# Attention steps of both blocks in another order, and experts' outputs added straight into x, in a four-layer transformer kernel

**Trace summary.** How to read it: one execution, slowest core, us unless ns; L and a number is a source line. 1 busy time by engine, 2 the same in 40 slices (tenths; PEclk the granted TensorE clock), 3 DMA queues, 4 the chain that set the end, 5 groups by cost and what they waited for, 6 DMA issues and landing times.

```text
span 2009.4 us, 26993 instructions
## 1 busy us (share of the span) xinstructions
PE 1880.9 (94%) x9005; PEld 1526.7 (76%) x9005; DVE 1461.6 (73%) x1683; ACT 1119.5 (56%) x1361; POOL 359.6 (18%) x291
## 2 busy tenths in 40 slices
PE   6889999979999998899989879999999999999996
PEld 5667886857888676688877668888888888888885
DVE  5547874464886576544467758888888989898997
ACT  5644444553444454344345437767676767676774
POOL 2722212442310463200035400000000000000000
PEclk9899999989999998899999899999999999999998
DMA  8328994416897341355454419999999999999994
GB/s 258 105 105 296 349 338 168 147 42 245 331 349 283 106 147 43 120 194 188 157 173 136 137 67 318 367 330 367 329 367 329 367 329 367 329 367 331 366 357 147
DMA packets 316743, 494.83 MB, mean 246 GB/s; under 512 B 23016, under 2 KB 238272, under 8 KB 310528
## 3 DMA queue, kind: packets, MB, share of 16 engines
q1 hardware_dynamic: 307584, 492.91, 71.1%
q10 hardware_dynamic: 8768, 0.65, 0.3%
q0 software_dynamic: 320, 0.36, 0.2%
HBM read 492.77 MB, written 1.10 MB: 246 GB/s over the span
## 4 chain that ended last, share of the span: by engine, by line
issue 44%; PE 43%; DVE 6%; ACT 4%; DMA 2%; POOL 1%; SPq 0%; POOLq 0%; DVEq 0%; ACTq 0%
PE bank L2211 12%; PE bank L2213 12%; PE bank L2212 12%; ACT w_hi L1790 2%; PE bank L2399 1%; ACT slab L1937 1%; PE bank L2421 1%; PE bank L2651 1%; DVE slab L1199 1%; DMA slab<-in_w_in 1%; PE bank L2381 1%; PE bank L2330 1%; DVE w_lo L894 1%; POOL w_lo L792 1%; DMA slab<-in_w_mlp_out 1%
## 5 line engine op out<-in xcount | busy, mean ns | idle before, releaser
L894 DVE TENSOR_TENSOR w_lo<-slab,w_hi 128x2048 fp32r<-128x2048 f32 x371 | 857.9, 2316 | 225.9 <-ACT w_hi L1790 225.9
L1790 ACT ACTIVATE w_hi<-slab 128x2048 fp32r<-128x2048 f32 (+2 forms) x421 | 797.2, 1899 | 379.2 <-PE bank L2213 252.1
L2211 PE MATMUL bank<-w_hi,hT_hi 128*128 128x512 f32 (+3 forms) x1660 | 651.1, 392 | 19.0 <-DVE hT_lo L943 4.5
L2213 PE MATMUL bank<-w_hi,hT_lo 128*128 128x512 f32 (+3 forms) x1660 | 637.2, 384 | 0.0
L2212 PE MATMUL bank<-w_lo,hT_hi 128*128 128x512 f32 (+3 forms) x1660 | 636.6, 384 | 0.0
L2211 PEld LDWEIGHTS bank<-w_hi,hT_hi 128*128 128x128 f32 x1660 | 315.4, 190 | 80.2 <-DVE w_lo L894 11.9
L2213 PEld LDWEIGHTS bank<-w_hi,hT_lo 128*128 128x128 f32 x1660 | 314.6, 190 | 59.1
L2212 PEld LDWEIGHTS bank<-w_lo,hT_hi 128*128 128x128 f32 x1660 | 315.8, 190 | 53.8
L792 POOL TENSOR_TENSOR w_lo<-slab,w_hi 128x512 fp32r<-128x512 f32 (+2 forms) x200 | 253.2, 1300 | 392.4 <-ACT w_hi L1790 392.4
L2211 PE MATMUL bank<-w_hi,hid_hi 128*128 128x512 f32 x684 | 268.3, 392 | 3.4 <-DVE hid_lo L1468 3.4
L2213 PE MATMUL bank<-w_hi,hid_lo 128*128 128x512 f32 x684 | 267.5, 391 | 0.0
(11 more groups left out here) (240 smaller groups left out, 1374.6 us busy)
## 6 DMA issues: line engine op xcount, KB each, us to landing
slab<-in_w_exp_gate SPq DMA_DIRECT2D x176, 512.0 KB, 5.3
slab<-in_w_exp_up SPq DMA_DIRECT2D x176, 512.0 KB, 6.3
slab<-in_w_exp_down SPq DMA_DIRECT2D x176, 512.0 KB, 5.9
slab<-in_w_ada SPq DMA_DIRECT2D x48, 1024.0 KB, 5.0
slab<-in_w_mlp_in SPq DMA_DIRECT2D x64, 512.0 KB, 6.4
slab<-in_w_mlp_out SPq DMA_DIRECT2D x64, 512.0 KB, 6.3
slab<-in_w_in SPq DMA_DIRECT2D x56, 512.0 KB, 5.1
slab<-in_w_out SPq DMA_DIRECT2D x32, 512.0 KB, 4.6
```

The costliest lines, as they stand in the source:

```text
L894: dve.tensor_tensor(w_lo[:, q, 0:n], raw(s)[:, 0:n], w_hi[:, q, 0:n].bitcast(F32), ALU.subtract).then_inc(lo_dve, 1)
L1790: act.activation(w_hi[:, q, 0:n], raw(s)[:, 0:n], ACT.Copy).then_inc(hi_done, 1)
L2211: pe.matmul(dst, a_hi, b_hi, start=start, stop=False)
L2213: return pe.matmul(dst, a_lo, b_hi, start=False, stop=stop_)
```

**Starting point.**

| what | value |
|---|---|
| median of 3 runs | 2012.37 us (2003.4 to 2012.9) |
| profiled execution | 2012.29 us, its span 2009.4 us |
| busy share of the span | PE 94%, PE weight load 76%, DVE 73%, ACT 56%, POOL 18% |
| mean granted TensorE clock | 0.97 |
| DMA | 494.83 MB, mean 246 GB/s |

**Reference program.**

```python
# block 1, two layers: two kinds of attention side by side, then a squared-ReLU MLP
h = rmsnorm(x, n1); proj = h @ w_in                      # -> qa, ka, va, qb, kb, vb
ya = global_gqa(axial_rope(rmsnorm(qa)), axial_rope(rmsnorm(ka)), va)
yb = dilated_window_attention(partial_rope(qb), partial_rope(kb), vb)
y = jnp.concatenate([rmsnorm(ya, out_norm_a), rmsnorm(yb, out_norm_b)], axis=-1)
x = x + y @ w_out
u = jnp.square(jax.nn.relu(rmsnorm(x, n2) @ w_mlp_in))
x = x + u @ w_mlp_out

# block 2, two layers; the second has the experts
mod = c_act @ w_ada[layer] + b_ada[layer]                # -> sh1, sc1, gt1, sh2, sc2, gt2
h = rms_norm(x, g_attn[layer]) * (1.0 + sc1) + sh1
y = hybrid_mixer(h, ...)     # y_a: the 64 best keys of each row; y_b: difference of two softmaxes; y_c: causal blocks
x = x + gt1 * y
h = rms_norm(x, g_ffn[layer]) * (1.0 + sc2) + sh2
f = swiglu(h, ...) if layer == 0 else moe_swiglu(h, ...)
x = x + gt2 * f
# at the end
out = rms_norm(x, g_final)

def moe_swiglu(h, w_router, w_gate, w_up, w_down):       # 8 experts
    top_val, top_idx = lax.top_k(h @ w_router, TOP_K_EXPERTS)
    combine = ...                                        # softmax of top_val at top_idx, 0 elsewhere
    out = jnp.zeros_like(h)
    for e in range(N_EXPERTS):
        out = out + combine[..., e:e + 1] * swiglu(h, w_gate[e], w_up[e], w_down[e])
    return out
```

**Change tried.** Block 1: from unit 2 on ACT copies the second half of the transposed scores too, which DVE did; the heads' transposes leave PSUM ahead of the split of tile 11; the second output tile moves one unit earlier and to another pair of banks, and the addition of the first behind the low part of the unit; the first step of the MLP puts DVE's lows of that step ahead of two of the three pieces of a modulation sum. Block 2: ACT splits tiles 2 and 3 ahead of the norm's transposes; POOL takes the low part of tile 2 from DVE; the transposes of the later heads move from steps 3 and 6 to steps 3 and 4, into an earlier place of the step; the rotation of the query of the selecting heads moves ahead of the normalisation, and the picks of the best keys end at step 4 and not at step 6. Experts: the row gt2 is multiplied into each expert's down sum before it is split into high and low, in two DVE steps per expert (`scaled_sum`), and `add_output` adds straight into x; `acc`, its zeroing and `fold` go. The end: the gain is multiplied together with the root for the first 128 rows.

Renamed semaphores, the path for experts with many rows, and functions moved without change are left out.

```diff
@@ -347,7 +347,7 @@
         FF0 = {l: TILE0[l] + tiles_in(l) + len(OUT_TILES) for l in LAYERS}
-        BY_DVE1, BY_DVE2 = range(2, 6), range(2, 5)
+        BY_DVE1, BY_DVE2 = range(2, 6), range(3, 5)
         POOLED = {TILE0[l] + k for l in LAYERS for k in range(tiles_in(l) + len(OUT_TILES))
@@ -486,6 +484,10 @@
             return h[:, t, o:o + HD]
...
+        def both_by_act(l, u):
...
+            return l < DEPTH and u >= 2
@@ -734,7 +736,7 @@
                                 row(mod_row(m, 5), nrow)
-                                sp.wait_ge(acc_zero, 1)
+                                sp.wait_ge(av_done, UNIT0[l] + UNITS[l])
                                 sp.dma_start(g_final, A["g_final_2"].rearrange("(a n) -> a n", a=1).broadcast_to([P, D])
@@ -843,13 +845,11 @@
                     norm_roots()
-                    lo_of(l, 1)
+                    lo_of(l, 1, 2)
                     lo_of(l, 5, 6, 7, 8, 9, 10, 11, 12, 13, 14)
                     root(8, TT * B2)
+                    pool.wait_ge(mx_done, 4 * (UNIT0[l] + UNITS[l] - 1))
                     lo_of(l, 15, 16)
-                    if l == MOE:
-                        pool.wait_ge(av_done, UNIT0[l] + UNITS[l])
-                        pool.memset(big[:, 0:TT * D], 0.0).then_inc(acc_zero, 1)
                     if l < MOE:
@@ -1149,8 +1149,9 @@
                 if l:
-                    pool_tiles(2)
-                lo(width_of(l, 2))
+                    pool_tiles(2 if l < DEPTH else 3)
+                if l < DEPTH:
+                    lo(width_of(l, 2))
                 lo(width_of(l, 3))
@@ -1284,37 +1285,37 @@
-                    def scaled(c, t, o):
+                    def scaled(c, t, o, banks):
                         at = x[:, t, c * COL:(c + 1) * COL]
-                        return dve.scalar_tensor_tensor(at, bank[(FA, PT)[c][t]][:, :], stat[:, 2, o + t:o + t + 1], at,
+                        return dve.scalar_tensor_tensor(at, bank[banks[c][t]][:, :], stat[:, 2, o + t:o + t + 1], at,
                                                         ALU.mult, ALU.add)
...
                         for t in range(TT):
-                            scaled(c, t, 2).then_inc(xp_done, 1)
+                            scaled(c, t, 2, (FA, SC)).then_inc(xp_done, 1)
...
                             dve.wait_ge(w_used, FREE_SPLIT + T0 + tiles_in(l) + 3 + c)
-                        updated(scaled(c, t, 4))
+                        updated(scaled(c, t, 4, (FA, PT)))
...
                             part_mean(2)
-                        if 0 <= n - 1 < NU:
+                        if 0 <= n - 1 < NU and not both_by_act(l, n - 1):
                             second_out(n - 1)
-                        if n == 8:
-                            dve.wait_ge(rstd_done, roots[0])
-                            add_part(0)
                         if n < NU:
...
                             y_low(n - 2)
+                        if n == 8:
+                            dve.wait_ge(rstd_done, roots[0])
+                            add_part(0)
                         if n == 0:
@@ -1413,6 +1414,11 @@
                         if 0 <= n - 1 < NU and not is_diff(l, n - 1):
                             second_out(n - 1)
+                        if n == 3:
+                            dve.wait_ge(pge_done, PGE0[l] + 6 * TT)
+                            dve.wait_ge(rope_c_done, m + 1)
+                            rope_of(heads_of(QA2, A2 + 1, HD), A2 + 1, 8, *r64, *late(A2 + 1), None)
+                            doubled(KA2, 0, rope_a_done)
                         if n < NU:
                             normalise(n)
@@ -1420,19 +1426,15 @@
                             dve.wait_ge(pge_done, PGE0[l] + 5 * TT)
                             rope_of(heads_of(QC2, 2 * C2, HD), 2 * C2, 8, *r64, *late(2 * C2), rope_c_done)
-                        if n == 3:
-                            dve.wait_ge(pge_done, PGE0[l] + 6 * TT)
-                            dve.wait_ge(rope_c_done, m + 1)
-                            rope_of(heads_of(QA2, A2 + 1, HD), A2 + 1, 8, *r64, *late(A2 + 1), None)
-                            doubled(KA2, 0, rope_a_done)
                         if n == 5:
                             diff_squares()
-                        if n < 6:
-                            for k in itertools.islice(picks, (10, 10, 4, 0, 4, 4)[n]):
+                        if n < 5:
+                            for k in itertools.islice(picks, (10, 10, 4, 4, 4)[n]):
                                 pick(k)
+                        if n == 4:
+                            finish_picks()
                         if n == 6:
                             diff_scale()
-                            finish_picks()
                         if n == 7:
                             diff_low()
@@ -1499,7 +1501,15 @@
-                    step(0, True)
+                    ada(0, 0)
+                    lo()
+                    lo()
+                    ada(0, 1)
+                    lo()
+                    for t in range(TT):
+                        hid_lo_part(ub, t, 4, bank[2 + t])
+                    lo()
+                    ada(0, 2)
                     with dve.Fori(0, J - 2) as j:
@@ -1622,13 +1630,26 @@
-                def output_low(n):
...
+                def scaled_sum(n, c):
...
+                    o = slice(c * COL, (c + 1) * COL)
+                    dve.wait_ge(row_in, 16 * rows_used[0])
+                    dve.tensor_tensor(y_scaled[:, o], bank[2 + c][:, :], rowg[:, o], ALU.mult).then_inc(yr_done, 1)
...
+                def scaled_low(n, c):
...
+                    o = slice(c * COL, (c + 1) * COL)
+                    dve.wait_ge(yr_done, 2 * n + c + 1)
+                    dve.wait_ge(ye_done, 2 * n + c + 1)
+                    dve.tensor_tensor(ye_lo[:, o], y_scaled[:, o], ye_hi[:, o].bitcast(F32), ALU.subtract).then_inc(yel_done, 1)
...
+                def output_low(n, used):
...
+                    dve.wait_ge(w_used, FREE_SPLIT + used)
                     for c in range(2):
-                        dve.wait_ge(ye_done, 2 * n + c + 1)
-                        dve.tensor_tensor(ye_lo[:, c * COL:(c + 1) * COL], bank[2 + c][:, :],
-                                          ye_hi[:, c * COL:(c + 1) * COL].bitcast(F32),
-                                          ALU.subtract).then_inc(yel_done, 1)
+                        scaled_sum(n, c)
+                    for c in range(2):
+                        scaled_low(n, c)
@@ -1636,7 +1657,7 @@
                         for c in range(2):
-                            at = acc[:, t, c * COL:(c + 1) * COL]
+                            at = x[:, t, c * COL:(c + 1) * COL]
                             dve.wait_ge(ma_done, 4 * n + 1)
@@ -1648,8 +1669,6 @@
                                 lo()
-                            else:
-                                fold(n)
                             gate_mul(dve, ub + n * MJ + j, 1, X_MACT, X_MACT2, [bank[0]])
@@ -1660,7 +1679,7 @@
                         if not first:
-                            output_low(n - 1)
+                            output_low(n - 1, t0 + i * (2 * MT) + MT * p + 2)
                         if not last:
@@ -1677,34 +1696,10 @@
-                def fold(n):
...
-                    dve.wait_ge(row_in, 16 * rows_used[0])
-                    dve.wait_ge(ma_done, 4 * n + 1)
-                    for t in range(TT):
-                        dve.tensor_tensor(acc[:, t, :], acc[:, t, :], rowg[:, :], ALU.mult).then_inc(ma_done, 1)
-                    for t in range(TT):
-                        dve.wait_ge(ma_done, 4 * n + 2 + t)
-                        dve.tensor_tensor(x[:, t, :], acc[:, t, :], x[:, t, :], ALU.add).then_inc(ma_done, 1)
...
                 def last_output(turn_):
...
                     we = wts[:, :, NE - 1:NE]
...
-                    def scaled_sum(c):
-                        if c:
-                            dve.wait_ge(w_used, FREE_SPLIT + t0 + (turn_ + 1) * NE * MT)
-                        else:
-                            dve.wait_ge(ysum_done, turn_ + 1)
-                        o = slice(c * COL, (c + 1) * COL)
-                        dve.tensor_tensor(y_scaled[:, o], bank[2 + c][:, :], rowg[:, o], ALU.mult).then_inc(yr_done, 1)
...
-                    def scaled_low(c):
-                        o = slice(c * COL, (c + 1) * COL)
-                        dve.wait_ge(yr_done, 2 * turn_ + c + 1)
-                        dve.wait_ge(ye_done, 2 * n + c + 1)
-                        dve.tensor_tensor(ye_lo[:, o], y_scaled[:, o], ye_hi[:, o].bitcast(F32), ALU.subtract).then_inc(yel_done, 1)
@@ -1713,47 +1708,43 @@
                         dve.scalar_tensor_tensor(at, bank[4 + 2 * t + c][:, :], we[:, t], at, ALU.mult, ALU.add
-                                                 ).then_inc(xu_done, 1)
...
-                    dve.wait_ge(ma_done, 4 * n + 5)
-                    scaled_sum(0)
-                    scaled_low(0)
```

(158 more changed lines are left out.)

**Estimate beforehand.** PE, busy 94% of the span, was taken to bound the kernel. Gains of 20 + 3.5 us less 16 us between experts made about 8 us: 2004 us, between 1990 and 2021 us 8 times in 10.

**Effect.** Slower: a run takes 0.62% more time than it did.

The changed kernel takes 2022.1 us (median of 6 runs, 2019.2 to 2024.8), beside 2007.8 us for the kernel before in the same runs. The ratio is 1.0062, with a 95% interval of 1.0043 to 1.0080: it is slower, by about 12 us after this ratio; the two medians lie 14.3 us apart. The profiled execution of the changed kernel has a span of 2023.0 us, against 2009.4 us before.

The account below looks back on a forecast made before the run.

Parts of the forecast that it names:

- one cost, between experts: Experts: two more DVE steps of about 0.7 us ahead of high and low parts; 16 us that PE can't make up.
- every wait taken from TensorE elsewhere shows in full: Whole kernel: PE is busy 94% of the span, so whatever shortens its waits outside the experts' stage shows in full.
- the 20 us that were forecast for attention: Four attention stages: gain of 20 us, since part of each PE wait only moves to the next link.
- four waits of TensorE that made 37 us: Attention: turned heads 13.6, normalised scores 11.9, masked maxima 6.5, low parts 5.3 us; the change acts on all four.
- 16 us of loss: Experts and end: six gathers at 2.5 us and a last scatter at 1.5 us make 16 us.
- 3.5 us back: Fold and end: the fold's stall of 2.49 us goes and the shorter end gives about 1 us.
- forecast 2.5: Between experts: DVE's additions, which the gather awaits, end about 2.5 us later, at each of six gathers.
- forecast 1.5, for the last one: Experts: a last scatter costs 1.5 us.
- the 2.49 us stall at the fold: At fold, claimed to go: a gain of 2.49 us.
- The way that was named as ending slower: Attention returns 5 us or less, each expert pays 2.5 to 3 us: about 2024 us; chance of ending slower 0.17.

**Why the prediction was wrong.**

**The main cause.** The changed kernel is slower because the first step of block 1's MLP reads two pieces of the modulation weights later than before. The loads stand in one queue, in program order; a load that waits for its buffer holds all loads behind it. So the next up weights of layer 0 were asked for at 177.49 us and not at 169.22, although the stage began 4.7 us sooner, and TensorE stood 8.94 and 1.93 us at the end of that chain (queue, ScalarE's split, the ReLU behind it in ScalarE's program, GpSimd's squares). The two MLP stages grew from 421.0 to 446.9 us. With only these reads put back in their old places the stages take 417.9 us and the kernel 1992.7 us, against 2022.1 us as changed; before the change it took 2009.5 us in the same runs as the former and 2007.8 us in those of the latter. In layer 0 the queue issued nothing between the two loads that start at 163.58 us and the load of 176.46 us, and the DMA share from 170 to 176 us was 0.00. The Trainium skill's page "DMA: Bandwidth & Descriptors", section "Anatomy of one DMA — SWDGE (gpsimd) path", states for transfers issued by GpSimd that "DMA engines do not wait on semaphores" and that the wait happens on the issuing sequencer. The trace agrees for this queue, which SyncE issues: the gap from 163.58 to 176.46 us lies between issues.

**The step that failed: the list of costs.** The prediction counted one cost, between experts, and held that every wait taken from TensorE elsewhere shows in full. It gave the MLP's first step no term at all. VectorE's order was read for what TensorE waits for (the lows of the hidden rows, 1.7 us in each layer), and not for what the moved reads release: two buffers that the load queue waits for. The missing term measured +25.9 us, more than the 20 us that were forecast for attention.

**Attention: the size near, in part by luck.** Forecast were 20 us, a little over half of four waits of TensorE that made 37 us (turned heads, normalised scores, masked maxima, low parts). The changed kernel's four attention stages are 24.8 us shorter, and attention's part alone brought the kernel to 1987.3 us from 2010.2 us in the same runs. But the four waits gave back only 9.4 us, from 37.3 to 27.9: turned heads fell from 13.6 to 6.4 us, masked maxima from 6.5 to 1.7 and low parts from 5.3 to 0.4, while normalised scores rose from 11.9 to 19.4 us. So waits were passed on, as the prediction said, and more of them than it counted. All of TensorE's idle time in these stages fell by 12.1 us, from 78.4 to 66.3 us. The other 12.7 us are TensorE's busy time, which no term of the prediction had: it fell from 494.9 to 482.2 us for the same products, at a granted clock of 0.90 to 0.96 against 0.89 to 0.94. That the clock alone did this is not shown.

**Experts: the way of the cost was right, and two misses cancelled.** Forecast were 16 us of loss less 3.5 us back, so 12.5; measured were 14.6 less 2.2, so 12.4. An expert's period grew from 99.5 to 101.6 us, 2.2 us in each of six (forecast 2.5), and the first scatter came 1.55 us later in the stage (forecast 1.5, for the last one). From the seventh expert's scatter to the end the kernel got 2.2 us shorter, not 3.5: the 2.49 us stall at the fold went, but VectorE then stood 1.39 us for ScalarE's split, and TensorE waits 1.96 us for the last hidden lows, where it waited 0.70 us. Without the product with gt2 for the first seven experts the period was 99.4 us, so the two added VectorE steps, with ScalarE's wait for them, are the cause. How they act can be read in the timeline of VectorE between two experts, after the change, with the first of the additions before it below:

```profile
1309.77 1.28 DVE L1637 TENSOR_TENSOR big<-bank,rowg 128x512 f32<-128x512 f32 x2
1311.22 1.29 DVE L1644 TENSOR_TENSOR w_lo<-big,w_hi 128x512 fp32r<-128x512 f32 x2 [0.17 <-ACT w_hi L2144]
1312.43 0.48 DVE L1623 TENSOR_SCALAR slab<-const,big 128x128 f32<-128x128 f32 x2
1313.54 2.29 DVE L894 TENSOR_TENSOR w_lo<-slab,w_hi 128x2048 fp32r<-128x2048 f32 x1 [0.64 <-ACT w_hi L1780]
...
1316.09 2.72 DVE L1662 SCALAR_TENSOR_TENSOR x<-bank,big,x 128x512 f32<-128x512 f32 x4
```

```profile
1312.61 2.72 DVE L1641 SCALAR_TENSOR_TENSOR big<-bank,big 128x512 f32<-128x512 f32 x4
```

The scaling takes 1.28 us, ScalarE can only then make the high part (the wait of 0.17), and its next split comes late (0.64); the additions start 6.3 us behind the scaling (1316.09 - 1309.77), where before the change they started 4.1 us behind the low parts that stood in its place (1312.61 - 1308.49), and the gather waits for them.

**The way that was named as ending slower**, to about 2024 us, came near the time by luck: attention was to give back 5 us or less and each expert to cost 2.5 to 3 us. Attention gave back nearly 25 us, and the MLP of block 1, which that way doesn't name, lost it.

**What to carry to other kernels.**

When a step of one engine is moved, ask what it releases as well as what it waits for: a read that frees a buffer is a load's start, and in an ordered queue it is the start of every load behind that one. Move the steps that feed a waiting engine, and leave buffer-freeing reads as early as they were; here the two could be had together, and 29 us (446.9 less 417.9) lay between two orders of the same step. On an engine without a gap between two stages, work that is added ahead of a shared hand-over can cost more than its length each time (here 1.28 us of work made a period 2.2 us longer); the wait that was saved once, 2.49 us at the fold, came back in part as other waits.

**What the runs showed of the hardware that was not expected.**

A long wait of TensorE cost more than its length. In layer 0's MLP after the change TensorE stood still for the 8.94 us up to 189.42, and the granted clock was 0.50, the lower level of 1.2 GHz, from 185 to 195 us. Columns: window, length, busy us of PE, PEld, DVE, ACT and POOL with instruction counts, granted clock of TensorE, DMA share, GB/s.

```profile
176.00:185.00 9.00, 4.47 (x20) 3.38 (x18) 2.14 (x1) 0.77 (x1) 0.00 (x0) 0.87 0.85 309
185.00:195.00 10.00, 3.65 (x12) 2.96 (x13) 8.83 (x4) 6.01 (x5) 5.62 (x2) 0.50 0.86 316
```

For the same products TensorE was busy 421.9 us in the two MLP stages, against 415.8 us before the change and 415.6 us with the reads put back in their old places, so about 6 of the 26 us lost were slower products and not waiting. Most of that stayed with shorter waits: with the read of the third piece alone moved forward by one place TensorE waited 7.5 us in these stages and not 22.7, and was still busy 420.4 us.

GpSimd's squares took longer beside VectorE. Two of them took 2.04 us while VectorE was idle and 5.62 us beside it. VectorE's low part of a tile, 2.29 us elsewhere, took 3.12 us when it began in the last microsecond of those squares, but the one beside their first 1.7 us (186.17, in the lines below) took its usual 2.29 us:

```profile
157.00 2.04 POOL L865 TENSOR_TENSOR slab<-slab 128x512 f32<-128x512 f32 x2 [4.86 <-ACT slab L2079]
186.79 5.62 POOL L865 TENSOR_TENSOR slab<-slab 128x512 f32<-128x512 f32 x2 [27.75 <-ACT slab L2067]
```

```profile
186.17 2.29 DVE L894 TENSOR_TENSOR w_lo<-slab,w_hi 128x2048 fp32r<-128x2048 f32 x1 [8.03 <-ACT w_hi L1780]
188.38 3.13 DVE L1488 SCALAR_TENSOR_TENSOR big<-slab,csilu,big 128x2048 f32<-128x2048 f32 x1
191.43 3.12 DVE L894 TENSOR_TENSOR w_lo<-slab,w_hi 128x2048 fp32r<-128x2048 f32 x1
```

So the squares that TensorE waited for after the late load were also slow ones. Before the change the squares of that step took 5.62 us as well, and TensorE did not wait for them. No run here took one of the two engines' work away, so that each slows the other is not shown.
